# The end of a macaron SwiGLU block: order of the last norms, their multiplications, the sum of squares and the store semaphores

**Trace summary.** One profiled execution on the slowest core, in us unless ns is written; L12 is line 12 of the kernel. 1 busy time (PEld: TensorE's weight loads), 2 busy tenths in 40 slices (PEclk: granted clock), 3 DMA queues, 4 the chain that ended last, 5 costly groups with the idle time before them and its releaser, 6 DMA issues.

```text
span 1129.0 us, 17460 instructions; the slowest of 8 cores (1126.7 to 1129.0 us)
## 1 busy us (share of the span) xinstructions
PE 1103.8 (98%) x6367; PEld 622.1 (55%) x6367; DVE 414.2 (37%) x813; ACT 307.8 (27%) x636; POOL 51.5 (5%) x101
## 2 busy tenths in 40 slices
PE   6999999999999999999999999999999999999995
PEld 2544444444444444444447766576576576666654
DVE  3421111248773112132445222124787722222225
ACT  4311111125443114111235211112464421111112
POOL 1100000000000000000000000000000000000000
PEclk9999999999999999999999999999999999999998
DMA  8984221652752645317492852233709536322024
GB/s 188 177 154 74 52 52 27 117 85 38 127 103 41 114 79 131 56 31 125 79 218 80 143 97 52 52 53 65 122 4 163 97 51 110 65 54 54 12 52 151
DMA packets 25060, 99.95 MB, mean 89 GB/s; under 512 B 2832, under 2 KB 9104, under 8 KB 18832
## 3 DMA queue, kind: packets, MB, share of 16 engines
q0 software_dynamic: 13968, 81.93, 42.6%
q1 hardware_dynamic: 10864, 16.89, 4.7%
q10 hardware_dynamic: 144, 0.02, 0.0%
HBM read 172.32 MB, written 8.42 MB: 160 GB/s over the span
## 4 chain that ended last, share of the span: by engine, by line
PE 96%; DVE 1%; DMA 1%; ACT 1%; issue 0%; SPq 0%; DVEq 0%; ACTq 0%
PE ps L449 89%; PE ps L457 7%; DMA xs<-xT 1%; DVE xs L501 0%; DVE hb L501 0%; PE ps L774 0%; PE ps L487 0%; PE ps L754 0%; ACT rstd L494 0%; ACT rstd L497 0%; DVE xs L707 0%; ACT sq L464 0%; SPq L735 0%; ACT silu L521 0%; DVE hid L524 0%
## 5 line engine op out<-in xcount | busy, mean ns | idle before, releaser
L449 PE MATMUL ps<-hb,ring 128*128 128x512 bf16 (+2 forms) x3800 | 659.6, 336 | 0.0
L449 PEld LDWEIGHTS ps<-hb,ring 128*128 128x128 bf16 x3800 | 371.7, 98 | 281.5
L449 PE MATMUL ps<-hid,ring 128*128 128x512 bf16 (+2 forms) x2040 | 357.6, 337 | 1.4 <-DVE xs L707 1.4
L449 PEld LDWEIGHTS ps<-hid,ring 128*128 128x128 bf16 x2040 | 199.5, 98 | 157.1 <-issue 1.7
L524 DVE TENSOR_TENSOR hid<-silu,ps 128x512 bf16<-128x512 f32 (+2 forms) x224 | 128.2, 575 | 414.6 <-PE ps L449 383.9
L521 ACT ACTIVATE silu<-ps 128x512 f32<-128x512 f32 (+2 forms) x224 | 112.9, 507 | 433.7 <-PE ps L449 397.8
L464 ACT ACTIVATE sq<-xs 128x512 bf16<-128x512 f32 (+2 forms) x152 | 77.4, 526 | 288.2 <-DVE xs L579 245.6
L579 DVE SCALAR_TENSOR_TENSOR xs<-ps,xs 128x512 f32<-128x512 f32 (+2 forms) x80 | 46.9, 586 | 166.4 <-PE ps L449 164.1
L430 POOL DMA_DIRECT2D ring<-wst x96 | 50.8, 533 | 1021.7 <-PE ps L449 814.3
L501 DVE SCALAR_TENSOR_TENSOR hb<-xs,gains_sb,rstd 128x512 bf16<-128x512 f32 (+2 forms) x128 | 69.4, 615 | 28.6 <-ACT rstd L497 28.6
L457 PE MATMUL ps<-hb,ring 128*128 128x512 bf16 (+2 forms) x424 | 74.9, 328 | 0.7 <-DVE hid L524 0.4
(11 more groups left out here) (38 smaller groups left out, 178.9 us busy)
## 6 DMA issues: line engine op xcount, KB each, us to landing
ring<-wst POOLq DMA_DIRECT2D x48, 1024.0 KB, 12.8
ring<-wst POOLq DMA_DIRECT2D x32, 704.0 KB, 7.4
ring<-wst POOLq DMA_DIRECT2D x8, 768.0 KB, 10.3
outT<-xs SPq DMA_DIRECT2D x12, 512.0 KB, 8.9
xs<-xT SPq DMA_DIRECT2D x8, 512.0 KB, 9.5
xs<-xT SPq DMA_DIRECT2D x12, 256.0 KB, 6.4
ring<-wst POOLq DMA_DIRECT2D x8, 256.0 KB, 10.9
xs<-xT SPq DMA_DIRECT2D x4, 264.0 KB, 5.4
```

Source lines behind the costliest of these rows:

```text
L449: ins = pe.matmul(banks[bank][:, 0:W], lhsT=l, rhs=r, start=(i == 0), stop=(i == n - 1))
```

**Old kernel.**

| what | before |
| --- | --- |
| time, median of 3 runs | 1131.07 us (1131.03 to 1358.12) |
| the profiled execution's own time | 1130.55 us |
| its span on the slowest core (core 5) | 1129.0 us (cores: 1126.7 to 1129.0) |
| TensorE busy | 1103.8 us, 98% |
| VectorE busy | 414.2 us, 37% |
| ScalarE busy | 307.8 us, 27% |
| granted TensorE clock, mean over the span | 0.995 to 0.997 of full speed |
| chain that ended last | TensorE 96%, VectorE 1%, DMA 1%, ScalarE 1% |

**Task.**

```python
def rms_norm(x, g):
    xf = x.astype(jnp.float32)
    y = xf * lax.rsqrt(jnp.mean(xf * xf, axis=-1, keepdims=True) + EPS)
    return (y * g.astype(jnp.float32)).astype(x.dtype)

def swiglu(h, w_gate, w_up, w_down):
    return (jax.nn.silu(h @ w_gate) * (h @ w_up)) @ w_down

# x: (4, 4096, 1024) float32, w_gate and w_up: 1024 x 2816, w_down: 2816 x 1024
x = x + 0.5 * swiglu(rms_norm(x, norm_ffn1), ...)
...    # token mixing: short convolution and pooling between two projections
x = x + 0.5 * swiglu(rms_norm(x, norm_ffn2), ...)
return rms_norm(x, norm_final)
```

**Patch.** In the last down projection:

- The last tile E is named `tail`. ScalarE multiplies each of its chunks of x by the final gain in place once the chunk is squared, and VectorE's `fin` then takes two chunks at a time, with the root broadcast over them. E's stores are issued by SyncE and ScalarE in turn.
- The square of E's last chunk is not added on VectorE. The `ss` step becomes two matmuls, one over the sum of seven squares and one over the last.
- The `fin` operations of C and D get a priority later by 20,000 ns, those of D in steps of 500 ns as before; the tiles D and E have their second-half matmuls added one by one, so that an `ss` can be placed inside a group.
- The ScalarE table for Ln is loaded by a one-column operation after the last SiLU of E.
- Stores of all tiles but A share two semaphores, one for each issuing engine. The closing wait takes each shared one once, at its full count.

```diff
@@ -274,10 +274,12 @@
             for op in self.ops[eng]:
                 for dep, kind in sorted(op.deps.items(), key=lambda kv: -kv[0].pos):
                     if dep.dma_key is not None:
-                        if maxdma.get(dep.dma_key, 0) >= dep.dma_cnt:
+
+                        cnt = self.dma_counts[dep.dma_key] if dep.dma_key[0] == "st" else dep.dma_cnt
+                        if maxdma.get(dep.dma_key, 0) >= cnt:
                             continue
-                        maxdma[dep.dma_key] = dep.dma_cnt
-                        op.waits.append(dep)
+                        maxdma[dep.dma_key] = cnt
+                        op.waits.append((dep.dma_key, 16 * cnt))
                         continue
                     if dep.eng == eng:
                         if eng == "pe":
@@ -458,8 +461,15 @@
                 banks[bank][:, 0:W], lhsT=l, rhs=r, start=start, stop=stop),
                 reads=reads, writes=[("ps", bank)], name=name + "1", cost=ns_pe(W))
 
-        def norm_accum(t, c):
+        def norm_accum(t, c, short=False):
+
             W = t.W
+            if short and c == DC - 1:
+                i = nxt("sq", NSQ)
+                S.add("act", lambda e, i=i, t=t, c=c: e.activation(out=sq[:, i, 0:t.W], in_=x_ap(t, c), func=AF.Square),
+                      reads=x_reg(t, c), writes=[("sq", i)], name="sq", cost=ns_act(W))
+                t.parts = [(sqf[:, t.sqf, 0:W], ("sqf", t.sqf)), (sq[:, i, 0:W], ("sq", i))]
+                return
             i = nxt("sq", NSQ)
             S.add("act", lambda e, i=i, t=t, c=c: e.activation(out=sq[:, i, 0:t.W], in_=x_ap(t, c), func=AF.Square),
                   reads=x_reg(t, c), writes=[("sq", i)], name="sq", cost=ns_act(W))
@@ -472,24 +482,27 @@
             else:
                 a, b = acc_ap(t), sq[:, i, 0:W]
                 rd = acc_reg(t) + [("sq", i)]
-            if c == DC - 1:
+            if c == DC - (2 if short else 1):
                 k = t.sqf = nxt("sqf", 2)
                 o, wr = sqf[:, k, 0:W], [("sqf", k)]
+                t.parts = [(o, ("sqf", k))]
             else:
                 o, wr = acc_ap(t), acc_reg(t)
             S.add("dve", lambda e, a=a, b=b, o=o: e.tensor_tensor(out=o, in0=a, in1=b, op=ALU.add),
                   reads=rd, writes=wr, name="sqadd", cost=160.0 + W / 1.92)
 
-        def norm_finish(t, gi, final=False, late=0.0, step=0.0):
+        def norm_finish(t, gi, final=False, late=0.0, step=0.0, paired=False):
+
             W = t.W
             bank = float_bank()
-            k = t.sqf
-            S.add("pe", lambda pe, bank=bank, k=k, W=W: pe.matmul(banks[bank][:, 0:W], lhsT=ones[:, :],
-                                                                rhs=sqf[:, k, 0:W], start=True, stop=True),
-                  reads=[("sqf", k), ("ones",)], writes=[("ps", bank)], name="ss", cost=ns_pe(W), floating=True)
-            norm_apply(t, bank, gi, final, late, step)
-
-        def norm_apply(t, bank, gi, final, late, step):
+            n = len(t.parts)
+            for k, (r, reg) in enumerate(t.parts):
+                S.add("pe", lambda pe, bank=bank, r=r, k=k, n=n, W=W: pe.matmul(banks[bank][:, 0:W], lhsT=ones[:, :],
+                                                                              rhs=r, start=(k == 0), stop=(k == n - 1)),
+                      reads=[reg, ("ones",)], writes=[("ps", bank)], name="ss", cost=ns_pe(W), floating=True)
+            norm_apply(t, bank, gi, final, late, step, paired)
+
+        def norm_apply(t, bank, gi, final, late, step, paired=False):
             W = t.W
             S.add("act", lambda e, t=t, bank=bank, W=W: e.activation(out=rstd_ap(t), in_=banks[bank][:, 0:W], func=AF.Ln,
                                                                      bias=epsb[:, 0:1], scale=1.0),
@@ -498,22 +511,32 @@
                   reads=rstd_reg(t), writes=rstd_reg(t), name="exp", cost=ns_act(W), table="ln")
             for c in range(DC):
                 o = x_ap(t, c) if final else h_ap(t, c)
+                if paired:
+
+                    if c % 2:
+                        pair = xs[t.xslot][:, c - 1:c + 1, t.xcol:t.xcol + W]
+                        S.add("dve", lambda e, t=t, pair=pair, W=W: e.tensor_tensor(
+                            out=pair, in0=pair, in1=rstd_ap(t).unsqueeze(1).broadcast_to([128, 2, W]), op=ALU.mult),
+                            reads=x_reg(t, c - 1) + x_reg(t, c) + rstd_reg(t), writes=x_reg(t, c - 1) + x_reg(t, c),
+                            name="fin", cost=ns_dve(2 * W))
+                        store_chunks(t, c - 1, 2, "act" if c % 4 == 3 else "sp")
+                    continue
                 S.add("dve", lambda e, t=t, c=c, gi=gi, o=o: e.scalar_tensor_tensor(
                     out=o, in0=x_ap(t, c), scalar=gains[:, gi, c:c + 1], in1=rstd_ap(t),
                     op0=ALU.mult, op1=ALU.mult),
                     reads=x_reg(t, c) + rstd_reg(t) + [("c_gains",)], writes=x_reg(t, c) if final else h_reg(t, c),
                     name="fin" if final else "napply", cost=ns_stt(W), late=late + step * c)
                 if final and c % 2 == 1:
-                    store_chunks(t, c // 2)
+                    store_chunks(t, c - 1, 2)
             t.sq = []
 
-        def store_chunks(t, q):
-            o0 = t.tok0 * DC + 2 * q * t.W
-            S.add("sp", lambda e, t=t, q=q, o0=o0: e.dma_start(
-                out=outT[:, o0:o0 + 2 * t.W].rearrange("p (c w) -> p c w", c=2),
-                in_=xs[t.xslot][:, 2 * q:2 * q + 2, t.xcol:t.xcol + t.W]),
-                reads=x_reg(t, 2 * q) + x_reg(t, 2 * q + 1), writes=[("out", t.name, q)],
-                dma_key=("st", t.xslot, t.xcol, q), name="store", nbytes=128 * 8 * t.W)
+        def store_chunks(t, c, n, eng="sp"):
+            o0 = t.tok0 * DC + c * t.W
+            S.add(eng, lambda e, t=t, c=c, n=n, o0=o0: e.dma_start(
+                out=outT[:, o0:o0 + n * t.W].rearrange("p (c w) -> p c w", c=n),
+                in_=xs[t.xslot][:, c:c + n, t.xcol:t.xcol + t.W]),
+                reads=[r for k in range(n) for r in x_reg(t, c + k)], writes=[("out", t.name, c)],
+                dma_key=("st", t.xslot, c) if t.is_first else ("st", eng), name="store", nbytes=128 * 4 * n * t.W)
 
         def ffn_evac(t, f, bg, bu):
             W = t.W
@@ -567,20 +590,26 @@
                 if left[s] == 0:
                     del slab_slot[("gu", k, s)]
 
-        def down(k, tiles, after):
+        def down(k, tiles, after, tail=None):
+
             for half in range(2):
                 for t in tiles:
                     W = t.W
                     for d in range(4 * half, 4 * half + 4):
                         slot = get_slab(("dn", k, d))
                         bank = next_bank()
+                        reg = [r for fc in range(FC) for r in hid_reg(t, fc)] + ring_reg(slot)
                         mm_group(bank, W, [(ring[:, slot, fc * 128: fc * 128 + 128], hid_ap(t, fc)) for fc in range(FC)],
-                                 [r for fc in range(FC) for r in hid_reg(t, fc)] + ring_reg(slot), name="down")
+                                 reg, name="down", fine_reads=([reg] * FC if tail and t is not tiles[0] and half else None))
                         S.add("dve", lambda e, t=t, d=d, bank=bank, W=W: e.scalar_tensor_tensor(
                             out=x_ap(t, d), in0=banks[bank][:, 0:W], scalar=0.5, in1=x_ap(t, d),
                             op0=ALU.mult, op1=ALU.add),
                             reads=[("ps", bank)] + x_reg(t, d), writes=x_reg(t, d), name="xupd", cost=ns_stt(W))
-                        norm_accum(t, d)
+                        norm_accum(t, d, short=t is tail)
+                        if t is tail:
+                            S.add("act", lambda e, t=t, d=d: e.mul(out=x_ap(t, d), in_=x_ap(t, d), mul=gains[:, G_FINAL, d:d + 1]),
+                                  reads=x_reg(t, d) + [("c_gains",)], writes=x_reg(t, d), name="xg", cost=ns_act(W),
+                                  late=20.0)
                     if half == 1:
                         after(t)
                 for d in range(4 * half, 4 * half + 4):
@@ -720,6 +749,11 @@
         S.add("act", lambda e: e.activation(out=t16[:, 0:1], in_=epsb[:, 0:1], func=AF.Ln), reads=[("eps",)], writes=[("t16",)],
               name="warm", cost=250, table="ln")
 
+        def table(func, name, reads):
+
+            S.add("act", lambda e: e.activation(out=tabs[:, 0:1], in_=epsb[:, 0:1], func=func), reads=[("eps",)] + reads,
+                  writes=[("tabs",)], name="table", cost=230, table=name)
+
         tiles = [TileD(i) for i in range(len(WIDTHS))]
         groups = [[tiles[i] for i in g] for g in GROUPS]
         for t in tiles:
@@ -802,8 +836,10 @@
         w_in([C, Dt, E])
         w_out([C, Dt, E], lambda t: norm_finish(t, G_FFN2))
         gateup(2, [C, Dt, E], 3)
-        down(2, [C, Dt, E], lambda t: norm_finish(t, G_FINAL, final=True, step=(0.0 if t is E else 500.0)))
```

(14 more changed lines are left out.)

**Predicted.** TensorE, busy 98% of the span, was taken as the bound, so only the tail could move: 2.0 + 0.4 + 0.6 + 0.7 - 0.2 = 3.5 us off 1131.07 gives 1127.5 us, range 1125.8 to 1129.4.

**Outcome.** New time over old: 0.9964, so close to no change.

The kernel after takes 1127.62 us (median of 18 runs) against 1131.57 us before (18 runs): 3.95 us less, a ratio of 0.9964 with a 95% interval of 0.9949 to 0.998. Executions in which the cores of a die ran at a lower clock, up to 1358 us, are left out of every ratio, before and after alike, and out of the time of experiment 2, where they are three of twelve.

The account below looks back on a forecast made before the run.

Parts of the forecast that it names:

- The change moves only what follows the last matmul: Whole kernel: TensorE is busy 98% of the span and no matmul goes away, so only the tail can move.
- The norm of D moved out of the way gives 2.0 us: VectorE, tail: E's last residual update starts some 0.2 us after the matmuls, not behind D's final norm; 2.0 us less.
- The last addition of squares taken off gives 0.4 us: VectorE, tail: an accumulating matmul replaces the last addition of squares (0.29 us); with its hand-over 0.4 us less.
- Four pieces of two chunks instead of eight of one give 0.6 us: VectorE, norm of the last tile: four 512-column pieces take 2.7 us instead of 3.26 in eight; 0.6 us less.
- the stores that come closer give back 0.1 to 0.3: Last tile's stores: four stores closer together give back 0.1 to 0.3 us, entered in the sum as 0.2.
- The closing list of waits gives 0.7 us: End of span: the 1.2 us after the last landing is semaphore waits, twenty before and six after; 0.7 us less.
- The way to a slower kernel: TensorE: a sum of squares inside a group, kept behind the first tile's norm, stalls it some 5 us; time 1132.5 us.

Follow-up runs that it names:

- experiment 2: The kernel before, with only the norm pieces of tiles C and D given a priority later by 20,000 ns: 1129.03 us, ratio 0.9978.

**Why the prediction was right, and which of its terms were off.**

The main cause of the measured gain is the order on VectorE at the end. Before, eight norm pieces of tile D (3.33 us) stood ahead of the last residual update of tile E, which therefore started 2.25 us after the last matmul; after the change it starts 0.11 us after it. That is 2.14 of the 3.90 us by which the tail behind the last matmul became shorter (12.75 to 8.85 us, medians of the cores). It was shown from both sides. With the later priority of the norm pieces and the split of the matmul groups both put back, and all else of the change kept, the update started 2.25 us late again, the tail was 10.94 us and the time 1129.62 us against 1127.62. The kernel before, with the later priority alone, had the update at 0.12 us, a tail of 10.62 and a time of 1129.03 us.

Point by point:

- *The change moves only what follows the last matmul.* Right: from the first down projection to the last matmul both kernels take 942.75 to 942.77 us, on all eight cores.
- *The norm of D moved out of the way gives 2.0 us.* Right, 2.14. The forecast credited the late place of that norm, and the runs show that this place is enough but is not needed. With only the priority put back the tail stayed at 8.83 us, because D's sum of squares, placed inside a running group, came early enough for D's eight pieces to end 1.0 us before the last matmul did. With only the matmuls added group by group again it stayed at 8.81. Either edit removes the wait, and both have to go before it returns.
- *The last addition of squares taken off gives 0.4 us.* Right: from the last square to the sum over partitions it was 0.65 us and is 0.14, so 0.51.
- *Four pieces of two chunks instead of eight of one give 0.6 us, and the stores that come closer give back 0.1 to 0.3.* The gain on VectorE was a little larger, 3.25 to 2.50 us. The term that was mis-sized is what is given back: with eight pieces put back alone the end came 3.28 us after the last piece instead of 3.71, so the pairs give back 0.43 us and are worth 0.33 by themselves. The trace shows why: while the last stores move, the 16 DMA engines are busy for their whole time (shares 1.02 and 1.06, at 348 and 360 GB/s). With eight pieces VectorE was already handing over 256 KB every 0.79 us, 332 GB/s, about as fast as it can leave; with four it is every 0.60 us, 437 GB/s. The page "DMA: Bandwidth & Descriptors" of the Trainium skill, section "Specifications", gives a limit of about 358 GB/s for one core at the HBM; the full stretches of these traces agree, at 318 to 360 GB/s.
- *The closing list of waits gives 0.7 us.* Right, 0.7: with a semaphore for each store put back the last store landed as fast as without (3.1 us), and the span ended 1.1 us after the landing instead of 0.4. The forecast counted twenty waits before and six after; behind the landing the traces have 16 and 2, the same difference of fourteen.
- *What was not forecast.* From the end of Exp to the first norm piece it was 0.45 us before and 0.10 in every other kernel run here, 0.35 us that no term had. No run isolates what took it away; it is gone with the changed order alone and with all but the changed order. With the changed order alone it bought nothing: the end came 0.36 us later behind the same eight pieces, and the tail fell by the 2.13 us of the update alone. The last sum over partitions also ran in 0.27 us instead of 0.37 on six of the eight cores, and Ln followed 0.10 us sooner. That is the TensorE clock: before, TensorE had no work for 3.8 us ahead of that sum, and on these six cores the granted clock had fallen to 0.50 (the lower level, 1.2 of 2.4 GHz) when it ran; on the other two it was still 1.00 and the sum took 0.27. After, 1.2 us without work precede it, the clock is 1.00 on all cores, and all take 0.27. In all eight kernels run here, that sum took 0.37 on exactly the cores, seven of 64, where the clock had already fallen.
- *The way to a slower kernel, a sum of squares inside a group that holds TensorE up by 5 us.* It did not come: in the kernel after, D's sum took its place between E's matmuls with no idle time of TensorE. The later priority is not what saved it: with that put back, C's eight norm pieces did delay D's updates, but D's sum still found its operand ready, and the stretch up to the last matmul stayed at 942.75 to 942.77 us.

The measured stages add up: 2.14 + 0.51 + 0.10 + 0.35 + 0.75 + 0.05 = 3.90 us, where the last term is what is left of 0.67 (waits) after 0.62 (landing) is given back; the times differ by 3.95. Of the 0.62, the four pieces account for 0.43; no run isolates the other 0.19. The forecast of 3.5 us had a give-back 0.4 too small and missed 0.35 + 0.10, and these errors cancelled; three of the other terms came out a little larger, 0.4 us together. That the forecast time, 1127.5 us, lies 0.1 us from the measured one is luck besides: it started from 1131.07 us, and the kernel before measured 1131.57 with more runs, which offsets the larger gain. Nothing was run on the early load of the Ln table by itself; it was in the kernel in which the wait returned, so it does not remove that wait.

**What to carry to other kernels.**

Where a kernel ends in a chain, lay the two kernels side by side from the last matmul and not from the start of the span, and read first what the first link of the chain waits for: here it was the closing work of another tile, which could have come later, ahead of it in a fixed list. When two edits remove the same wait, putting back one at a time makes both look worthless, so put back both. And before the last producer is made faster, look at whether the stores behind it already fill the DMA engines; a wait list behind the last landing is pure time, about 0.05 us for each semaphore.

**What the runs showed of the hardware.**

- A wait on a semaphore that has long been reached still costs: fourteen of them on SyncE took 0.7 us behind the last landing, one every 0.05 us.
- Four stores of 256 KB issued every 0.60 us are bound by the DMA engines, at 348 and 360 GB/s and busy shares of 1.02 and 1.06, and not by VectorE. From the issue of the last one to the first closing wait it was 3.3 us (median of the cores); with eight pieces put back alone, and a store every 0.79 us, it was 2.9, and in the kernel before 2.7.
- The body of the program takes 942.75 to 942.77 us on each of the eight cores in the profiled executions of all eight kernels, while the cores of one execution end up to 3 us apart: most of that difference arises before the first large group of matmuls (it starts at 16.9 to 18.8 us on the cores before, at 16.5 to 19.8 after).
- The granted TensorE clock can fall between two matmuls of a tail: after 3.8 us without work it was at 0.50 on six of eight cores and at 1.00 on two, and the same 256-column matmul took 0.37 us on the six and 0.27 on the two.
